# Hybrid decoder layer on 8 cores: one weight piece loaded ahead of two row blocks, first constants on another queue, orders of the first half rearranged

**Trace summary.** The page is one execution under the profiler, slowest core; times in us unless marked ns, Lnnn a source line. Parts: engine busy times, 40 slices in busy tenths (PEclk is TensorE's granted clock), DMA queues, the critical chain, the costliest instruction groups (busy, mean ns, idle before and its releaser), DMA issues.

```text
span 260.9 us, 5070 instructions; the slowest of 8 cores (257.3 to 260.9 us)
## 1 busy us (share of the span) xinstructions
PE 241.1 (92%) x1630; PEld 116.1 (45%) x1630; DVE 148.1 (57%) x250; ACT 176.8 (68%) x270; POOL 89.2 (34%) x94
## 2 busy tenths in 40 slices
PE   5588989999999978999999999998999999999994
PEld 1265434455454434434445454444444444444541
DVE  1577441188767755344516886150747886896752
ACT  3748688979986494767799968875776664438500
POOL 1289000267725638400101774131246132211110
PEclk9999999999999999999999999999999999999999
DMA  5999999994799646993043333920040175554046
GB/s 152 240 279 210 170 223 175 165 171 71 207 312 282 164 123 167 291 199 111 0 35 65 65 111 45 275 95 13 5 128 3 23 251 185 178 181 163 0 178 240
DMA packets 23786, 38.81 MB, mean 149 GB/s; under 512 B 14288, under 2 KB 14960, under 8 KB 23617
## 3 DMA queue, kind: packets, MB, share of 16 engines
q1 hardware_dynamic: 19919, 27.50, 36.4%
q0 software_dynamic: 3696, 10.91, 23.5%
q10 hardware_dynamic: 146, 0.08, 0.2%
HBM read 34.67 MB, written 11.21 MB: 176 GB/s over the span
## 4 chain that ended last, share of the span: by engine, by line
PE 62%; DMA 14%; ACT 8%; issue 7%; DVE 4%; POOL 2%; ACTq 0%; SPq 0%; DVEq 0%; POOLq 0%
PE BB L537 25%; PE BB L687 15%; PE BB L596 8%; DMA win<-w_in 8%; DMA hT<-hn 3%; DMA xb<-xh 3%; PE BS L631 3%; PE BO L651 2%; ACT L757 2%; PE BB L606 2%; ACT hn L780 2%; PE BB L528 1%; PE BB L613 1%; DVE PT L981 1%; ACT PT L867 1%
## 5 line engine op out<-in xcount | busy, mean ns | idle before, releaser
L537 PE MATMUL BB<-hT,win 128*128 128x512 bf16 x408 | 96.5, 379 | 1.7 <-ACT sga L838 1.4
L687 PE MATMUL BB<-wout,mixT 128*128 128x512 bf16 x256 | 61.4, 379 | 0.2 <-DVE mixT L960 0.2
L537 PEld LDWEIGHTS BB<-hT,win 128*128 128x128 bf16 x408 | 37.9, 97 | 46.7 <-issue 6.7
L867 ACT ACTIVATE PT<-BS 128x1024 bf16<-128x1024 f32 x32 | 32.8, 1024 | 25.1 <-PE BS L631 16.7
L757 ACT ACT_TABLE_LOAD x36 | 46.2, 1283 | 2.6 <-PEq L236 2.0
L1138 POOL TENSOR_TENSOR mixt<-og,sga 128x512 bf16<-128x512 f32 x16 | 23.3, 1453 | 68.2 <-DVE og L996 62.4
L1120 POOL TENSOR_TENSOR pta<-uT 128x527 f32<-128x527 f32 x16 | 19.2, 1199 | 73.7 <-DVE dT L946 27.4
L981 DVE TENSOR_TENSOR PT<-PT,cstf 128x1024 bf16<-128x1024 bf16 x32 | 27.2, 854 | 18.6 <-ACT PT L867 18.3
L687 PEld LDWEIGHTS BB<-wout,mixT 128*128 128x128 bf16 x256 | 23.8, 98 | 27.4 <-issue 2.3
L596 PE MATMUL BB<-win,hT 128*128 128x512 bf16 x128 | 30.7, 379 | 1.8 <-ACT lnb L857 1.2
L896 DVE SCALAR_TENSOR_TENSOR hn<-xb,st,nwb_s 128x1024 bf16<-128x1024 f32 x16 | 21.6, 1349 | 11.5 <-ACT st L786 11.4
(11 more groups left out here) (139 smaller groups left out, 250.0 us busy)
## 6 DMA issues: line engine op xcount, KB each, us to landing
xb<-xh SPq DMA_DIRECT2D x12, 512.0 KB, 8.0
yb<-xh SPq DMA_DIRECT2D x12, 512.0 KB, 6.9
y<-yb SPq DMA_DIRECT2D x12, 512.0 KB, 3.2
win<-w_in POOLq DMA_DIRECT2D x9, 512.0 KB, 18.4
xb<-xh POOLq DMA_DIRECT2D x4, 512.0 KB, 10.2
wout<-w_out POOLq DMA_DIRECT2D x8, 256.0 KB, 34.6
y<-xb SPq DMA_DIRECT2D x3, 512.0 KB, 2.8
nvs<-cv SPq DMA_DIRECT2D x3, 256.0 KB, 12.6
```

What stands on the lines that cost most here:

```text
L537: ins = h.matmul(bank[:, 0:T], win[:, j, k, :], H[:, k, 0:T], start=(k == 0), stop=(k == 7))
L687: ins = h.matmul(bank[:], mixT[src % 2][:, m, b * 128:(b + 1) * 128], wout[:, m, nh * 512:(nh + 1) * 512], start=(m == 0), stop=(m == 7))
L867: h.activation(out=PT[(n - 1) % NPT][:].rearrange("p h q -> p (h q)"), in_=scores(step[1], step[2]), func=AF.Exp, scale=0.125).then_inc(s_ ...
```

**Starting point.**

| | us |
|---|---|
| median of 3 runs | 261.26 (261.16 to 261.41) |
| the profiled execution's own time | 262.43 |
| its span, slowest core (core 1) | 260.9 |
| spans of the other cores | 257.3 to 259.0 |
| TensorE busy | 241.1 (92%) |
| ScalarE busy | 176.8 (68%) |
| VectorE busy | 148.1 (57%) |
| GpSimd busy | 89.2 (34%) |

**Task.**

```python
z = _rms(x, norm_w) @ w_in          # (T,1024) @ (1024,2304)
q,k,v,g_a,u,g_p = split(z)          # q,k get a per-head RMS norm
# branch A: sliding window of 128, 8 query heads on 2 kv heads, sinks
p = softmax(concat([where(valid, q·k/8, NEG_INF), sink]))[..., :-1];  attn_o = p @ v
# branch B: 4 channel groups, trailing mean over 2/4/8/16 positions minus the token,
#           times w_pool per group, times pool_scale
y = x + concat([attn_o * silu(g_a), pool_o * silu(g_p)]) @ w_out
```

**Modification.** Piece 3 of w_in, the second loaded, goes ahead of row blocks 5 and 6 (tile 1) in LOADS. The load of the first constants (cst, 73 KB, with the identity for the transposes) is issued by SyncE's queue behind row block 0, and no longer by ScalarE's queue. The lists of TensorE, ScalarE, VectorE and SyncE are rearranged in their first halves; GpSimd's list is as it was. No operation is added, taken away or resized. The banks of TensorE's products are numbered anew with it.

```diff
-LOADS = [('w', 0), ('x', 4), ('x', 5), ('x', 6), ('w', 3), ('x', 7), ('w', 4), ('w', 2), ('w', 5), ('w', 6),
+LOADS = [('w', 0), ('x', 4), ('w', 3), ('x', 5), ('x', 6), ('x', 7), ('w', 4), ('w', 2), ('w', 5), ('w', 6),
...
     "PE": """
-        xt.0@0 warm.0.3 warm.5.3 xt.1@1 xt.2@2 warm.1.5 z1.0.1@3 xt.3@0 z1.0.0@1 z.0.0 xt.4@2 z.0.1 warm.6.5
-        z1.h.0@0 z.h.0 nrm.0.0@2 warm.3.2 z1.0.6@3 nrm.h.0@2 z.0.6 z1.0.7@1 nrm.0.6@2 xt.5@0 z.0.7 xt.6@2
-        z1.0.8@0 nrm.0.7@3 z.0.8 z1.0.9@2 z1.0.4@3 z.0.9 nrm.0.8@1 z.0.4 z1.0.5@1 z.0.5 nrm.0.9@0 ga1.0.1@3
-        ga1.0.2@1 ga1.0.0@0 ga.0.0 sc.0.0 z1.h.1@2 z.h.1 ga.0.1 ga.0.2 ga1.0.3@0 ga.0.3 z1.0.3@2 z.0.3 z1.h.2@1
+        xt.0@3 xt.1@0 warm.5.3 warm.0.3 xt.2@1 warm.1.5 z1.0.1@2 xt.3@3 z1.0.0@0 z.0.0 xt.4@1 z.0.1 z1.h.0@3
+        z.h.0 nrm.0.0@1 warm.6.5 z1.0.6@2 z.0.6 nrm.h.0@1 z1.0.7@1 nrm.0.6@0 xt.5@3 warm.3.2 z.0.7 xt.6@3
+        z1.0.8@0 nrm.0.7@2 z.0.8 z1.0.9@3 z1.0.4@2 nrm.0.8@1 z.0.9 z.0.4 z1.0.5@1 z.0.5 nrm.0.9@0 ga1.0.1@2
+        ga1.0.2@1 ga1.0.0@0 ga.0.0 z1.h.1@3 ga.0.1 z.h.1 ga.0.2 sc.0.0 ga1.0.3@3 z1.0.3@0 z.0.3 sc.0.1 ga.0.3
...
     "ACT": """
-        xs.0 xs.1 xs.2 xs.3 xs.4 xs.5 z.0.0 xs.6 z.0.1 z.h.0 nrm.0.0 nrm.h.0 z.0.6 nrm.0.6 z.0.7 nrm.0.7 z.0.8
-        xs.7 nrm.0.8 z.0.9 z.0.4 z.0.5 nrm.0.9 xs.8 ga.0.0 z.h.1 ga.0.1 ga.0.2 sc.0.0 ga.0.3 z.0.3 z.h.2 sc.0.1
+        xs.0 xs.1 xs.2 xs.3 xs.4 z.0.0 xs.5 z.0.1 xs.6 z.h.0 nrm.0.0 nrm.h.0 z.0.6 nrm.0.6 z.0.7 nrm.0.7 z.0.8
+        xs.7 nrm.0.8 z.0.4 z.0.9 z.0.5 nrm.0.9 xs.8 ga.0.0 z.h.1 sc.0.0 ga.0.1 ga.0.2 z.0.3 ga.0.3 z.h.2 sc.0.1
...
     "DVE": """
-        xh.0 xh.1 xh.2 xe.0 xe.1 xe.2 xh.3 xe.3 xh.4 xe.4 xh.5 xh.6 nq.0.0 nq.h.0 xe.5 nq.0.6 xe.6 nq.0.7 xh.7
-        nq.0.8 nq.0.9 mk.0.0 pd.0.1 mk.0.1 xh.8 eb.0.0 pd.0.0 xe.7 xe.8 te.0.0 mk.0.2 pp.0.0 pd.0.2 xh.9 pp.0.2
+        xh.0 xh.1 xe.0 xh.2 xe.1 xe.2 xh.3 xe.3 xh.4 xe.4 xh.5 xh.6 nq.0.0 nq.h.0 xe.5 nq.0.6 xe.6 nq.0.7 nq.0.8
+        nq.0.9 mk.0.0 xh.7 mk.0.1 pd.0.1 xh.8 eb.0.0 pd.0.0 xe.7 xe.8 te.0.0 mk.0.2 pp.0.0 pd.0.2 xh.9 pp.0.2
...
     "SP": """
-        sld ld.13 ld.10 ld.11 ld.12 xr0 ld.14 xd.10 xd.11 out.0.0.1 xd.12 ld.15 xd.13 out.0.1.1 ld.16 out.0.2.1
-        ld.17 old.5 old.4 old.1 old.7 xd.15 xd.14 td.1.0 xd.16 xd.17 out.0.3.1 td.1.1 old.3 old.0 out.1.0.1
+        sld ld.10 ld.11 ld.13 xr0 xd.10 ld.12 ld.14 xd.11 ld.15 out.0.0.1 ld.16 xd.12 xd.13 out.0.1.1 out.0.2.1
+        ld.17 old.1 old.5 old.4 xd.14 old.7 old.0 xd.15 old.3 td.1.0 xd.16 xd.17 out.0.3.1 out.1.0.1 td.1.1
...
@@ -758,7 +758,6 @@
                     loaded.append(name)
 
             h.dma_start(out=nw_row, in_=nw_d).then_inc(s_nw, 16)
-            h.dma_start(out=cst[:, 0:NCST1], in_=cst_d[:, 0:NCST1]).then_inc(s_cst, 16)
             table(LOG_EXP)
...
@@ -1157,6 +1156,8 @@
             nmisc = 0
             for n in range(4):
                 h.dma_start(out=xb[n][:], in_=x_rows(n)).then_inc(s_xb[n], 16)
+                if n == 0:
+                    h.dma_start(out=cst[:, 0:NCST1], in_=cst_d[:, 0:NCST1]).then_inc(s_cst, 16)
```

More of the change, by code:

```diff
@@ L66 @@
     "PE": """
-        xt.0@0 warm.0.3 warm.5.3 xt.1@1 xt.2@2 warm.1.5 z1.0.1@3 xt.3@0 z1.0.0@1 z.0.0 xt.4@2 z.0.1 warm.6.5
-        z1.h.0@0 z.h.0 nrm.0.0@2 warm.3.2 z1.0.6@3 nrm.h.0@2 z.0.6 z1.0.7@1 nrm.0.6@2 xt.5@0 z.0.7 xt.6@2
-        z1.0.8@0 nrm.0.7@3 z.0.8 z1.0.9@2 z1.0.4@3 z.0.9 nrm.0.8@1 z.0.4 z1.0.5@1 z.0.5 nrm.0.9@0 ga1.0.1@3
-        ga1.0.2@1 ga1.0.0@0 ga.0.0 sc.0.0 z1.h.1@2 z.h.1 ga.0.1 ga.0.2 ga1.0.3@0 ga.0.3 z1.0.3@2 z.0.3 z1.h.2@1
-        z.h.2 z1.0.14@3 sc.0.1 z1.0.2@0 z1.0.17@1 z.0.17 z.0.2 z.0.14 pv.0.0 pv.0.1 z1.0.16@2 z.0.16 xt.7@0
@@ new lines @@
+        z.h.0 nrm.0.0@1 warm.6.5 z1.0.6@2 z.0.6 nrm.h.0@1 z1.0.7@1 nrm.0.6@0 xt.5@3 warm.3.2 z.0.7 xt.6@3
+        z1.0.8@0 nrm.0.7@2 z.0.8 z1.0.9@3 z1.0.4@2 nrm.0.8@1 z.0.9 z.0.4 z1.0.5@1 z.0.5 nrm.0.9@0 ga1.0.1@2
+        ga1.0.2@1 ga1.0.0@0 ga.0.0 z1.h.1@3 ga.0.1 z.h.1 ga.0.2 sc.0.0 ga1.0.3@3 z1.0.3@0 z.0.3 sc.0.1 ga.0.3
+        z1.h.2@2 z.h.2 z1.0.14@1 z1.0.2@3 z1.0.17@2 z.0.2 pv.0.0 z.0.17 pv.0.1 z.0.14 z1.0.16@0 z.0.16 sc.0.2
+        xt.7@2 z1.1.1@3 xt.8@0 tr.0.0@1 z1.0.15@2 z.0.15 pp.0.0@1 sc.0.3 z.1.1 z1.1.15@1 z1.1.9@0 pp.0.2@3 z.1.9
@@ new lines @@
+        pp.0.1@2 pv.0.2 xt.9@3 sc.0.4 nrm.1.9@2 z.1.15 z1.1.2@3 pv.0.3 ga1.1.0@2 sc.0.5 z1.1.16@0 z.1.16 ga.1.0
+        tr.0.1@1 z1.1.5@0 hist.0@2 hist.1@1 z.1.5 z.1.2 pv.0.4 pv.0.5 z1.1.3@2 pp.0.3@1 sc.0.6 z.1.3 z1.1.4@3
+        z.1.4 out1.0.0.0@0 sc.0.7 out1.0.0.1@2 out.0.0.0 tr.0.2@1 out.0.0.1 ga1.1.1@3 ga.1.1 out1.0.1.0@1
+        pp.1.1@0 z1.1.17@2 out.0.1.0 z.1.17 ga1.1.2@3 pv.0.6 out1.0.2.1@1 pv.0.7 ga.1.2 out1.0.1.1@0 out.0.1.1
+        out1.0.2.0@2 out.0.2.0 pp.1.2@3 out.0.2.1 z1.2.6@0 tr.0.3@3 z.2.6 z1.2.3@2 z.2.3 z1.1.8@1 nrm.2.6@3
@@ new lines @@
+        z1.1.0@2 pp.1.3@3 z.1.0 z.1.8 nrm.1.0@3 z1.2.2@0 z.2.2 z1.2.8@3 nrm.1.8@2 z1.2.5@0 z.2.8 z1.1.6@2
+        nrm.2.8@1 z.1.6 z.2.5 z1.2.7@1 nrm.1.6@3 z.2.7 z1.1.7@0 out1.0.3.0@3 nrm.2.7@2 out.0.3.0 z.1.7
+        out1.0.3.1@2 out.0.3.1 nrm.1.7@3 ga1.1.3@1 ga.1.3 kt.0@2 z1.2.17@3 sc.1.0 z1.2.4@0 z.2.4 z1.1.14@1
+        z.1.14 sc.1.1 z.2.17 z1.2.15@0 z1.2.16@2 z.2.15 z.2.16 pv.1.0 pv.1.1 pp.1.0@1 kt.1@0 sc.1.2 z1.2.14@3
+        pp.2.1@2 z1.2.1@0 sc.1.3 z.2.14 pv.1.2 z.2.1 sc.1.4 ga1.2.0@1 ga.2.0 out1.1.0.1@2 out1.1.0.0@0 out.1.0.0
@@ new lines @@
+        pp.2.0@1 sc.1.5 pv.1.3 out.1.0.1 z1.3.1@3 pp.2.2@0 z1.3.0@1 z.3.0 z.3.1 sc.1.6 nrm.3.0@2 pv.1.4 z1.2.0@0
+        z.2.0 z1.3.4@3 pv.1.5 pp.2.3@2 sc.1.7 z.3.4 z1.3.16@2 z.3.16 z1.3.17@1 z.3.17 z1.3.3@2 z.3.3 nrm.2.0@3
+        z1.3.9@1 z.3.9 z1.3.6@3 nrm.3.9@2 z1.3.14@0 z.3.6 z.3.14 nrm.3.6@2 zt.s@1 z1.3.7@2 zk.s@3 z1.3.2@1 z.3.2
+        ga1.2.1@0 ga.2.1 tt.s@1 tk.s@3 pv.1.6 z.3.7 nrm.s.0@0 ga1.2.2@0 pv.1.7 snk@1 nrm.3.7@3 ga.2.2 z1.3.8@1
+        ga1.2.3@3 ga.2.3 z.3.8 pps@2 ssc@0 out1.1.1.0@3 z1.2.9@2 nrm.3.8@0 out.1.1.0 z.2.9 z1.3.5@0 nrm.2.9@3
@@ new lines @@
+        z.3.5 z1.3.15@1 spv@30 sc.2.0 z.3.15 out1.1.1.1@2 sc.2.1 fin_u@3 out.1.1.1 out.s.0.1@0 pv.2.0 pv.2.1
+        sc.2.2 out1.1.2.0@2 out.1.2.0 out1.1.3.0@1 sc.2.3 out1.1.2.1@0 pv.2.2 out.1.2.1 pv.2.3 sc.2.4 ga1.3.0@2
+        out1.1.3.1@0 sc.2.5 ga.3.0 out.1.3.0 out.1.3.1 pv.2.4 sc.2.6 out1.2.0.0@3 out.2.0.0 pv.2.5 sc.2.7
+        out1.2.0.1@2 out1.2.1.1@1 out.2.0.1 sc.3.0 pp.3.1@0 out1.2.1.0@3 pv.2.6 out.2.1.0 pv.2.7 pp.3.3@2
+        out.2.1.1 pp.3.2@0 sc.3.1 out1.2.2.0@3 out.2.2.0 pv.3.0 sc.3.2 out1.2.2.1@1 pp.3.0@2 out.2.2.1 sc.3.3
@@ L97 @@
+        pv.3.1 ga1.3.1@3 out1.2.3.0@0 out.2.3.0 sc.3.4 pv.3.2 out1.2.3.1@2 out.2.3.1 pv.3.3 sc.3.5 ga.3.1
+        ga1.3.2@1 ga.3.2 sc.3.6 tr.3.0@0 pv.3.4 ga1.3.3@2 out1.3.0.0@3 tr.3.1@1 pv.3.5 out.3.0.0 ga.3.3 sc.3.7
+        out1.3.0.1@0 out.3.0.1 tr.3.2@3 pv.3.6 pv.3.7 out1.3.1.0@1 out.3.1.0 out1.3.2.0@3 out1.3.1.1@2 tr.3.3@0
+        out.3.1.1 out1.3.2.1@1 out.3.2.0 out.3.2.1 out1.3.3.1@2 out1.3.3.0@0 out.3.3.0 out.3.3.1
     """,
     "ACT": """
-        xs.0 xs.1 xs.2 xs.3 xs.4 xs.5 z.0.0 xs.6 z.0.1 z.h.0 nrm.0.0 nrm.h.0 z.0.6 nrm.0.6 z.0.7 nrm.0.7 z.0.8
@@ L100 @@
-        xs.7 nrm.0.8 z.0.9 z.0.4 z.0.5 nrm.0.9 xs.8 ga.0.0 z.h.1 ga.0.1 ga.0.2 sc.0.0 ga.0.3 z.0.3 z.h.2 sc.0.1
-        z.0.2 z.0.17 z.0.16 z.0.14 sc.0.2 xs.9 sc.0.3 z.1.1 z.0.15 z.1.9 nrm.1.9 sc.0.4 z.1.15 z.1.16 ga.1.0
-        sc.0.5 xs.10 z.1.2 z.1.5 sc.0.6 z.1.3 xs.11 sc.0.7 z.1.4 xs.12 ga.1.1 xs.13 ga.1.2 z.1.17 xs.14 z.2.6
+        xs.0 xs.1 xs.2 xs.3 xs.4 z.0.0 xs.5 z.0.1 xs.6 z.h.0 nrm.0.0 nrm.h.0 z.0.6 nrm.0.6 z.0.7 nrm.0.7 z.0.8
+        xs.7 nrm.0.8 z.0.4 z.0.9 z.0.5 nrm.0.9 xs.8 ga.0.0 z.h.1 sc.0.0 ga.0.1 ga.0.2 z.0.3 ga.0.3 z.h.2 sc.0.1
@@ L103 @@
+        z.0.2 z.0.17 z.0.14 z.0.16 sc.0.2 xs.9 sc.0.3 z.1.1 z.0.15 z.1.9 nrm.1.9 sc.0.4 z.1.15 z.1.16 ga.1.0
+        sc.0.5 xs.10 z.1.2 z.1.5 sc.0.6 z.1.3 xs.11 z.1.4 sc.0.7 xs.12 ga.1.1 xs.13 z.1.17 ga.1.2 xs.14 z.2.6
         xs.15 z.2.3 nrm.2.6 z.1.0 nrm.1.0 z.1.8 z.2.2 nrm.1.8 z.2.8 nrm.2.8 z.1.6 z.2.5 nrm.1.6 z.2.7 nrm.2.7
-        z.1.7 nrm.1.7 ga.1.3 sc.1.0 z.2.4 z.1.14 sc.1.1 z.2.17 z.2.15 z.2.16 sc.1.2 xs.16 sc.1.3 xs.17 z.2.1
+        z.1.7 nrm.1.7 ga.1.3 sc.1.0 z.2.4 z.1.14 sc.1.1 z.2.15 z.2.16 z.2.17 sc.1.2 xs.16 sc.1.3 xs.17 z.2.1
@@ L110 @@
     "DVE": """
-        xh.0 xh.1 xh.2 xe.0 xe.1 xe.2 xh.3 xe.3 xh.4 xe.4 xh.5 xh.6 nq.0.0 nq.h.0 xe.5 nq.0.6 xe.6 nq.0.7 xh.7
-        nq.0.8 nq.0.9 mk.0.0 pd.0.1 mk.0.1 xh.8 eb.0.0 pd.0.0 xe.7 xe.8 te.0.0 mk.0.2 pp.0.0 pd.0.2 xh.9 pp.0.2
-        pp.0.1 mk.0.3 xe.9 nq.1.9 eb.0.1 mk.0.4 pd.0.3 te.0.1 hist.0 hist.1 mk.0.5 xh.10 pp.0.3 eb.0.2 mk.0.6
-        xh.11 te.0.2 mk.0.7 pd.1.1 out.0.0.0 out.0.0.1 pd.1.0 xh.12 pp.1.1 out.0.1.0 xh.13 eb.0.3 pd.1.2 pp.1.2
-        out.0.1.1 te.0.3 out.0.2.0 out.0.2.1 pd.1.3 pp.1.3 nq.2.6 nq.1.0 nq.1.8 xh.14 nq.2.8 nq.1.6 xh.15
@@ L116 @@
[L116 to L120, removed]
@@ L121 @@
-        out.2.1.0 eb.2.3 mk.3.0 out.2.1.1 mk.3.1 pp.3.3 mk.3.2 out.2.2.0 pp.3.2 pp.3.0 eb.3.0 out.2.2.1 mk.3.3
```

(15 more changed lines are left out.)

**After the run.** New time over old: 1.0026, so close to no change.

The changed kernel took 262.05 us (median of 22 runs, 261.14 to 263.10), the kernel before 261.21 us (22 runs). The ratio is 1.0026, 95% interval 1.0014 to 1.0039: 0.3% slower. The two profiled executions do not show it in the slowest core's span (260.5 us against 260.9 us); it shows in the mean over the cores and in the moments at which stages begin.

What follows compares the result with a forecast made beforehand. Where the change acts, the prediction took the kernel as bound by both DMA engines and TensorE. Gains of 0.3 us at the gate wait and 0.3 us later, less 0.2 us, made about 0.4 us less: 260.9 us, range 259.4 to 262.3 us.

Steps and rivals of the forecast that it cites:

- the early piece gives room and costs nothing: Second-loaded w_in piece: its own wait ends no visible idle time, so loading it early gives room, not time.
- later idle time and the wait of the gates for w_in take up most of the fillers' delay: Between first projection and gates: later idle time and the DMA-bound wait at 38.34 us should absorb most of the delay.
- a wait of 0.3 us: First transposes at 9.54 us: constants earlier gain 0.3 us, ending in idle time before the second transposes.
- six fillers behind the second transposes push the first projection: Six filler matmuls (2.77 us), moved, could push the first projection from 16.29 us to about 18 us.
- the strongest way to the other side: The fillers' 1.7 us delay is not taken up, about 1 us reaches the gates: 262.3 us; slower given 0.32.
- at most 0.69 us is free there at once: First gate matmuls at 38.34 us wait 0.69 us for w_in pieces, which might land earlier; 0.3 us counted.
- the two waits of 1.4 us between 91 and 99 us: TensorE stands still for ScalarE's silu and for dT; new orders may close part, 0.3 us counted.
- -0.3 us at the gates: Gain counted at the first gate matmuls' wait for w_in, 0.3 us of at most 0.69 us.
- -0.3 us later: Gain counted at TensorE's waits for silu and dT between 91 and 99 us: 0.3 us.
- +0.2 us of new waits: Loss allowed for new small waits, place not named: 0.2 us.

**Why the prediction was wrong.**

**The main cause.** The kernel became 0.3% slower (262.05 us against 261.21 us) because ScalarE, which works its list in order, comes to row block 5 3.3 us later: its squares start at 21.98 us instead of 18.71 us (mean of the cores). Two parts of the change do this, and each is nearly enough by itself. The second-loaded w_in piece, now ahead of block 5, pushes block 5's landing from 18.4 us to 21.9 us. And the six filler matmuls behind the second transposes push the K product from 17.10 us to 18.69 us, while ScalarE's new list wants K squared ahead of block 5. In five of eight cores the late data came last, in three the late K product.

What stands behind block 5 in ScalarE's list is late with it: the copy of V and the logs of K's and the halo's mean squares, for which TensorE waits three times (0.50, 0.74 and 0.61 us in the slowest core). The gate matmuls start 1.95 us later (37.40 to 39.35 us), and 1.06 us of that comes back behind them.

The runs show both parts. The new load order alone, in the kernel before, cost 1.2% (265.84 us against 262.81 us, ratio 1.0095 to 1.0152). The changed kernel with the old load order alone had its gates still at 39.25 us (ratio 0.9995, 0.9970 to 1.0021), and with the old place of the fillers alone at 39.83 us (1.0032, 1.0001 to 1.0063). With both put back the gates start at 37.93 us, and the kernel was faster than the kernel before (ratio 0.9977, 0.9962 to 0.9992). Likewise with the load order and two places of ScalarE's list put back, so that block 5 comes ahead of K again (0.9971, 0.9950 to 0.9993).

**The steps that failed.** Two steps of the prediction failed, and both left out ScalarE's list.

The first: it said that the early piece gives room and costs nothing, since no wait for that piece was to be seen in the trace. It looked only at what comes earlier. With GpSimd's queue issuing in the order of LOADS and the DMA engines busy without a pause (share 1.01 to 1.03 from 13 to 39 us), a piece of 512 KB ahead of block 5 delayed block 5 by 3.5 us, and it was never asked who reads block 5 and what stands behind that reader.

The second: it said that later idle time and the wait of the gates for w_in take up most of the fillers' delay. With block 5 on time, 1.3 us of it reached the gates (39.25 us with the fillers late, 37.93 us with them early, both with the old load order).

The row to ask was ScalarE's. In the kernel before, the squares of block 5 began at 19.41 us right behind the halo's, and the K product, done at 19.84 us, was squared only at 21.44 us. That cost nothing, as TensorE came to those squares at 23.80 us. The new list turns the two around and puts a wait for K in front of block 5.

The Trainium skill says in "PSUM — Partial Sum Buffer", section "Engine vs sequencer instructions", that the queues of ScalarE, VectorE and GpSimd are strictly first in, first out. The traces agree: with only the place of the fillers put back, ScalarE stood still for 2.45 us until block 5 was there at 22.28 us (core 4), and the V product, made at 21.60 us and standing behind block 5 in the list, was copied only at 24.30 us.

**The constants.** It was predicted that their earlier arrival ends a wait of 0.3 us and that nothing comes of it, since the second transposes wait for their own row block. That held: the first transposes wait for hn (8.89 us) and no longer for the constants, and then TensorE stands still until 12.20 us for the second block. The move of the constants was not tried by itself, but it is also in the two kernels that were faster than the kernel before, so it is not what the change lost by.

**The fillers.** It was predicted that six fillers behind the second transposes push the first projection from 16.29 us to about 18 us and that later idle time takes most of it up; the strongest way to the other side was that 1 us of it reaches the gates, which gave 262.3 us. The shift came (15.52 to 17.13 us in the mean). By TensorE's own list it was taken up: the halo's products started at the same time as before (22.5 us against 22.7 us, median of the cores). But it had a second way to the gates, by the K product and ScalarE's new list. So the way to the other side was right in size when the load order is left as it was; in the changed kernel the late block 5 hides it, and that its 262.3 us lies close to the measured 262.05 us is in part luck. Where ScalarE does block 5 ahead of K the late fillers cost nothing that the time shows: there the first projection started at 17.55 us, and the kernel was still 0.3% faster than the kernel before.

**The wait of the gates for w_in.** It was predicted that at most 0.69 us is free there at once, and 0.3 us were counted, since bytes in flight sooner might land these pieces earlier. The later of the two landed at 37.3 us before and at 37.8 us after (means), so no gain is to be seen there. In the changed kernel the wait is gone, because TensorE comes 1.95 us later: a wait that vanishes is no gain. In the kernel with the load order and ScalarE's places put back it was there again in three cores (0.6 to 0.9 us).

**The waits behind the gates.** It was predicted that the two waits of 1.4 us between 91 and 99 us shrink and give 0.3 us. The wait for dT (0.9 to 1.4 us, in all cores) went, the one for silu had been in one core only, and from the gates to a common point near 180 us the changed kernel needs 143.44 us against 144.22 us, so 0.78 us less. All kernels with the new lists need 142.7 to 143.7 us there, and the one with the new load order alone 144.2 us, so this gain belongs to the new lists. Behind that point the changed kernel needs 0.28 us less, for which no run shows a cause. The term was right in kind and too small. Part of the gain is taken by a new wait of 0.2 to 2.3 us for a transposing DMA in five of eight cores. With SyncE's old list that wait was there too (0.2 to 1.0 us in seven cores), so that list is not its cause; why it differs from core to core stays open.

**The sum.** Predicted was -0.3 us at the gates, -0.3 us later and +0.2 us of new waits. Measured in the traces: +1.95 us at the gates, -1.06 us later, +0.89 us together, beside +0.84 us in the times. What stays open is the exact share of the load order within the changed kernel: with it alone put back the ratio fell from 1.0026 to 0.9995, and the two intervals overlap. Where the fillers' place was put back too, the old load order brought the ratio from 1.0032 to 0.9977, and these intervals do not overlap.

**What to carry to other kernels.**

A load moved ahead is a load of something else moved back; where the DMA engines are busy without a pause, look up the reader of what is pushed back, and everything that stands behind it in that engine's list. Work that an engine does without a pause, ahead of a step whose result nobody needs yet, is cheap where it stands; placed behind a step that has to wait, it starts later by that wait, and so does all that follows it in the list. And when undoing one part of a change brings nothing, look whether a second part holds the same instruction at the same time, before its cause is dismissed.

**What the runs showed of the hardware that was not expected.**

The new load order in the kernel before cost more than the late block itself. From 24 to 27 us TensorE worked 0.76 of 3.00 us in core 4, and from 27 to 30 us its granted clock was 0.50, where the changed kernel had 1.00 in all cores. Four matmuls of 512 columns, 1.02 us at full clock, took 1.84 us there (TensorE's timeline of that core):

```profile
24.75 0.59 PE L489 MATMUL BS<-onesb 128*128 128x512 bf16 x2 [0.73 <-ACT sq L817]
26.85 1.84 PE L537 MATMUL BB<-hT,win 128*128 128x512 bf16 x4 [1.51 <-ACT Vall L822]
```

The four cores in which this happened started their gates 1.9 us later than the other four (mean of 42.6, 41.9, 41.3 and 42.2 us against that of 39.8, 39.9, 40.8 and 40.1 us). Not all of that is the clock: some of these cores also waited longer.

What decides in which core the clock falls, this run does not show. All eight cores waited 1.5 us for the copy of V and 0.7 to 2.0 us ahead of it for the squares of K. Core 6, which kept its clock, waited 1.61 us and then 1.51 us; core 3, which lost it, 1.48 and 1.51 us, and core 4 0.73 and 1.51 us. From 24 to 27 us cores 6 and 3 were busy for 0.81 us each. In the changed kernel, with waits of up to 1.25 us for the copy of V, the clock stayed in all cores, and so it did with the place of the six fillers put back (up to 1.61 us). Both also differ from this kernel in the place of seven other fillers, which was not tried by itself.

The Trainium skill, in "TensorE: Matmul & The Clock Gate", section "Part 1: The HAM clock gate (the "warmup" mystery)", names two levels of TensorE's clock, 1.2 GHz when it idled and 2.4 GHz when it is busy. The granted clock of 0.50 in this run, half of full speed, agrees.
